# Rotary partners by ScalarE's transfers between partitions instead of a permutation product

## The edit

For each q/k chunk ScalarE issues eight transfers, each of 16 partitions x 512 values (32 KB), from the normalised chunk into the buffer rope, with neighbouring quarters exchanged. The signs move from the permutation matrix into the sine table. The products, their PSUM bank and the waits for it go. VectorE multiplies the fetched partners by the sine in place. A chunk's transfers are issued behind ScalarE's work on block 6, 9, 10, 12 or 13, after waiting for the normalised chunk.

```diff
-TURN_IN = {7: 0, 10: 1, 11: 2}
+PARTNERS_BEHIND = {6: 0, 9: 1, 10: 2, 12: 3, 13: 4}
...
-            def rotate(c, turns):
-                pe.wait_ge(znorm, c + 1)
-                pe.wait_ge(mod_set, GROUPS1 + turns)
-                if c:
-                    pe.wait_ge(rot_read, c)
-                pe.matmul(psum[:, 6, :], con[:, C_ROT:C_ROT + P], z[:, c, 0:T_L], start=True, stop=True).then_inc(rot_done, 1)
...
-                        if t == 1:
-                            rotate(QK - 2, N_MID - 1)
...
-                        if c == 2 and b in TURN_IN:
-                            rotate(TURN_IN[b], sum(at < b for at in MID_TURN))
...
-                    rots = sum(at <= b for at in TURN_IN)
-                    if rots and b < N_IN - 1:
-                        pe.wait_ge(rot_read, rots)
...
-            rotate(QK - 1, N_MID - 1)
...
-            pe.wait_ge(rot_read, QK)
...
+            def fetch_partners(c):
+
+                act.wait_ge(znorm, c + 1)
+                if c >= 2:
+                    act.wait_ge(qk_ready, c - 1)
+                run = HD // 4
+                for r in range(PARTNER_RUNS):
+                    act.dma_start(rope[run * r:run * (r + 1), c % 2, 1, :], z[run * (r ^ 1):run * (r ^ 1) + run, c, 0:T_L]).then_inc(partners_in[c % 2], 16)
...
+                if b in PARTNERS_BEHIND:
+                    fetch_partners(PARTNERS_BEHIND[b])
...
             def place_turn(c):
-                v.wait_ge(rot_done, c + 1)
-                v.tensor_tensor(rope[:, c % 2, 1, :], psum[:, 6, :], con[:, C_SIN:C_SIN + T_L], ALU.mult).then_inc(rot_read, 1)
+                v.wait_ge(partners_in[c % 2], 16 * PARTNER_RUNS * (c // 2 + 1))
+                v.tensor_tensor(rope[:, c % 2, 1, :], rope[:, c % 2, 1, :], con[:, C_SIN:C_SIN + T_L], ALU.mult).then_inc(turned_by_sin, 1)
                 settle()
-                v.wait_ge(rot_read, c + 1)
+                v.wait_ge(turned_by_sin, c + 1)
                 v.tensor_tensor(z[:, c, 0:T_L], rope[:, c % 2, 0, :], rope[:, c % 2, 1, :], ALU.add).then_inc(qk_ready, 1)
```

More of the change, by code:

```diff
@@ L90 @@
 IN_KINDS = [("a", 0), ("g", 0), ("a", 1), ("g", 1), ("k", 0), ("a", 2), ("g", 2), ("q", 1), ("q", 2), ("a", 3), ("g", 3), ("q", 3), ("q", 4), ("v", 0)]
+PARTNER_RUNS = P // (HD // 4)
 QK_BLOCK = [b for b, (kind, _) in enumerate(IN_KINDS) if kind in "kq"]
@@ L123 @@
 V_END = V_SINK + HEADS
-C_ID, C_SEL, C_ROT, C_MASK, C_IOTA, C_SUM, C_COS, C_SIN, C_AT = 0, 128, 130, 258, 898, 1026, 1028, 1540, 2052
+C_ID, C_SEL, C_MASK, C_IOTA, C_SUM, C_COS, C_SIN, C_AT = 0, 128, 130, 770, 898, 900, 1412, 1924
 C_END = C_AT + CAND
@@ L295, in build @@
         scaled = sem("scaled"); h_ready = sem("h_ready"); lin_act = sem("lin_act"); lin_dve = sem("lin_dve"); spread = sem("spread")
-        znorm = sem("znorm"); rd_set = sem("rd_set"); rd_turned = sem("rd_turned"); rd_laid = sem("rd_laid"); root_summed = sem("root_summed"); root_inverse = sem("root_inverse"); rooted = sem("rooted"); rot_done = sem("rot_done"); rot_read = sem("rot_read"); qk_ready = sem("qk_ready"); sc_done = sem("sc_done")
+        znorm = sem("znorm"); rd_set = sem("rd_set"); rd_turned = sem("rd_turned"); rd_laid = sem("rd_laid"); root_summed = sem("root_summed"); root_inverse = sem("root_inverse"); rooted = sem("rooted"); partners_in = [sem("partners_in0"), sem("partners_in1")]; turned_by_sin = sem("turned_by_sin"); qk_ready = sem("qk_ready"); sc_done = sem("sc_done")
         sc_read = sem("sc_read"); mx_ready = sem("mx_ready"); ex_done = sem("ex_done"); p_ready = sem("p_ready"); tp_done = sem("tp_done")
@@ L373, in _ @@
             sp.dma_start(x[:], x_in).then_inc(ld_x, 16)
-            sp.dma_start(con[:, 0:C_ROT], consts[:, 0:C_ROT]).then_inc(ld_sel, 16)
+            sp.dma_start(con[:, 0:C_MASK], consts[:, 0:C_MASK]).then_inc(ld_sel, 16)
             for j in range(1, N_LEAD):
@@ L379, in _ @@
                 sp.dma_start(ring[:, at % RING], wblk[at]).then_inc(ring_in[at % RING], 16)
-            for dst, src in ((con[:, C_ROT:], consts[:, C_ROT:]), (kc, kctx), (vc, vctx)):
+            for dst, src in ((con[:, C_MASK:], consts[:, C_MASK:]), (kc, kctx), (vc, vctx)):
                 sp.dma_start(dst, src).then_inc(ld_con, 16)
@@ L1951, in constants @@
     quarter = HD // 4
[L1952 to L1958, removed]
     q, k = np.arange(P)[:, None], np.arange(P)[None, :]
@@ L1971, in constants @@
     con[:, C_COS:C_COS + T_L] = np.cos(ang)
-    con[:, C_SIN:C_SIN + T_L] = np.sin(ang)
+    first = (np.arange(P) % (2 * quarter) < quarter)[:, None]
+    con[:, C_SIN:C_SIN + T_L] = np.where(first, -np.sin(ang), np.sin(ang))
     return con
```

## What the kernel has to compute

```python
def rot(t, cc, ss):
    t1, t2 = t[..., :AXIS_FREQS], t[..., AXIS_FREQS:]      # AXIS_FREQS = 16
    return jnp.concatenate([t1 * cc - t2 * ss, t2 * cc + t1 * ss], axis=-1)
...
z = h @ w_in                                # q, k, v and conv input in one projection
q = apply_axial_rope(rms_norm(q, q_norm), cos, sin)
k = apply_axial_rope(rms_norm(k, k_norm), cos, sin)
attn = latent_attention(q, k, v, ctx_kv[0], ctx_kv[1], attn_sink)
conv = conformer_conv(u, conv_dw, conv_dw_b, conv_ln_g, conv_ln_b, conv_pw)
x = x + g1 * (jnp.concatenate([attn, conv], axis=-1) @ w_out)
x = x + g2 * peer(rms_norm(x, norm2) * (1.0 + sc2) + sh2)  # 16384 experts
```

## Where the time went without the edit

| | |
|---|---|
| time, median of 3 runs | 1734.19 us (1733.57 to 1737.68) |
| profiled execution: its own time | 1735.71 us |
| profiled execution: its span | 1733.9 us |
| granted TensorE clock, mean | 0.984 |
| TensorE busy | 1656.7 us, 96% |
| VectorE busy | 1554.1 us, 90% |
| ScalarE busy | 865.3 us, 50% |
| GpSimd busy | 653.9 us, 38% |

### Its profile

One profiled execution on the slowest core, in us unless ns is written; L12 is line 12 of the kernel. 1 busy time (PEld: TensorE's weight loads), 2 busy tenths in 40 slices (PEclk: granted clock), 3 DMA queues, 4 the chain that ended last, 5 costly groups with the idle time before them and its releaser, 6 DMA issues.

```text
span 1733.9 us, 29686 instructions
## 1 busy us (share of the span) xinstructions
PE 1656.7 (96%) x9219; PEld 1388.4 (80%) x9219; DVE 1554.1 (90%) x3207; ACT 865.3 (50%) x2431; POOL 653.9 (38%) x644
## 2 busy tenths in 40 slices
PE   6999989999947999999999999999999999999997
PEld 4566658866636888899998899999989999998896
DVE  3887863499999998999999999999999999999998
ACT  3222583337788994444444444444444444444444
POOL 0000000044558993444444444344444444444442
PEclk9999999999978999999999999999999999999999
DMA  9343202211136779999999999999999999999996
GB/s 358 123 147 120 74 4 85 74 49 61 49 122 206 201 222 349 401 396 403 412 394 393 404 406 397 410 403 401 404 396 397 398 412 389 401 402 404 391 395 216
DMA packets 129315, 505.90 MB, mean 292 GB/s; under 512 B 9184, under 2 KB 64096, under 8 KB 79968
## 3 DMA queue, kind: packets, MB, share of 16 engines
q0 software_dynamic: 36864, 268.45, 38.4%
q1 hardware_dynamic: 92096, 236.49, 36.8%
q10 hardware_dynamic: 288, 0.13, 0.0%
HBM read 477.18 MB, written 25.10 MB: 290 GB/s over the span
## 4 chain that ended last, share of the span: by engine, by line
DVE 36%; DMA 22%; issue 19%; PE 17%; ACT 2%; POOL 1%; DVEq 1%; SPq 0%; POOLq 0%; ACTq 0%
DMA slab<-table,ixr 21%; DVE slab L1755 9%; PE psum L501 7%; DVE slab L1705 5%; DVE ulo L1646 5%; PE psum L739 3%; DVE slab L1745 3%; DVE vlo L1732 2%; DVE slab L1709 2%; DVE slab L1740 2%; PE psum L502 2%; DVE wlo L1728 1%; POOL slab L1886 1%; DVE slab L1560 1%; DMA slab<-wblk 1%
## 5 line engine op out<-in xcount | busy, mean ns | idle before, releaser
L1886 POOL DMA_INDIRECT slab<-table,ixr x256 | 422.0, 1649 | 605.1 <-DVE slab L1755 554.2
L851 PE MATMUL psum<-hhi,uhi 128*128 128x384 f32 x1008 | 339.1, 336 | 2.4 <-issue 2.1
L851 PE MATMUL psum<-hhi,ulo 128*128 128x384 f32 x1008 | 338.2, 335 | 0.0
L851 PE MATMUL psum<-hlo,uhi 128*128 128x384 f32 x1008 | 337.6, 335 | 0.0
L1755 DVE SCALAR_TENSOR_TENSOR slab<-slab,cf 128x1024 f32<-128x1024 f32 x252 | 323.2, 1282 | 15.4 <-DVE slab L1755 1.6
L1745 DVE SCALAR_TENSOR_TENSOR slab<-slab,h2tok 128x1024 f32<-128x1024 f32 x256 | 312.0, 1219 | 27.5 <-DMA slab<-table,ixr 27.3
L865 PE MATMUL psum<-vhi,whi 128*128 128x512 f32 x762 | 297.6, 391 | 3.1 <-DVE wlo L1728 3.1
L865 PE MATMUL psum<-vhi,wlo 128*128 128x512 f32 x762 | 300.0, 394 | 0.0
L865 PE MATMUL psum<-vlo,whi 128*128 128x512 f32 x762 | 299.8, 393 | 0.0
L501 PE MATMUL psum<-slab 128*128 128x512 f32 x464 | 239.1, 597 | 2.9 <-ACT slab L932 1.7
L1206 ACT CAST whi<-slab 128x384 fp32r<-128x384 f32 x127 | 65.3, 514 | 307.1 <-DVE slab L1740 307.1
(11 more groups left out here) (243 smaller groups left out, 2775.4 us busy)
## 6 DMA issues: line engine op xcount, KB each, us to landing
slab<-ublk SPq DMA_DIRECT2D x64, 1024.0 KB, 9.2
slab<-vtab SPq DMA_DIRECT2D x63, 1024.0 KB, 9.0
slab<-wblk SPq DMA_DIRECT2D x90, 512.0 KB, 4.5
g_dram<-slab SPq DMA_DIRECT2D x11, 1984.0 KB, 9.2
slab<-g_dram SPq DMA_DIRECT2D x31, 704.0 KB, 8.8
slab<-table,ixr POOLq DMA_INDIRECT x256, 10.1
slab<-slab SPq DMA_DIRECT2D x42, 64.0 KB, 10.8
x<-x_in SPq DMA_DIRECT2D x1, 2560.0 KB, 9.8
```

What stands on the lines that cost most here:

```text
L851: last = pe.matmul(psum[:, b, 0:ND], w[:, c, :], m[:, c, :], start=(m_ == 0), stop=(m_ == 3 * DC - 1))
L1886: pool.indirect_dma_start(out=rows[:, sl % GR, :], out_offset=None, in_=table, in_offset=bass.IndirectOffsetOnAxis(ap=ixr[:, half, half_co ...
```

## On the chip

New time over old: 1.0064, so slower.

The changed kernel takes 1743.53 us (median of 6 runs, 1741.09 to 1748.19) against 1732.22 us of the kernel before (6 runs); the ratio is 1.0064 with a 95% interval of 1.0043 to 1.0085, so about 11 us slower, at least 7.4 us. The profiled execution took 1743.32 us, its span is 1741.4 us, 7.5 us more than the 1733.9 us of before.

The account below looks back on a forecast made before the run. The prediction took TensorE to bound the kernel where the change acts. Stalls of 4.5 and 3.6 us at chunks 3 and 4, less 2 us gained, plus 2 us competition, gave +8 us: 1742 us, range 1736 to 1748.

Parts of the forecast that it names:

- The length of a fetch: Partners of one chunk: eight ScalarE issues at 0.40 us plus 1.6 us landing, at least 4.8 us; competition 1 us more.
- the 1 us of competition: Chunks 3 and 4: landings compete with the weight blocks' transfers, estimated at 1 us more for each of the two.
- The start of the fetch for chunk 3: Issues follow ScalarE's root of chunk 4, ending at 179.74; partners in at about 184.5, so VectorE stands 4.5 us.
- The first three chunks and the gain from the products: VectorE's later idle time absorbs chunks 0 to 2; TensorE gains 3.4 us, about 2 us reaching VectorE before the stalls.
- Passing it on: Stages behind the attention's start: they follow in order and should pass the delay of +8 us on whole.
- +8 us: Whole kernel: 8.1 us of stalls at chunks 3 and 4, less 2 us gained, plus 2 us competition, giving 1742 us.
- The strongest way to the other side: Issues overlap, landings hide behind the taps, VectorE hardly waits; the products' 3.4 us gain remains: 1730 us, no own chance.
- The other rival: Unread-transfers run: occupying ScalarE 5 us a chunk or slowing weight blocks causes most of the loss, 1738 us or more; no chance.

## Afterwards

### Why the prediction was right, and which of its terms were off

The main cause of the slowdown: at the last two q/k chunks (chunks 3 and 4) VectorE stands for the transfers, 6.54 and 5.77 us, where it had stood 1.04 and 0.49 us for a product on TensorE. That adds 10.78 us in a place where VectorE's order (last taps, last normalisation, masks) leads straight into the attention. Two places in VectorE's order serve below to say how far a kernel is: the inverse root of chunk 4, which VectorE takes just before it turns chunk 3 (178.76 us before, 177.37 us in the changed kernel), and the marker, its mean for the convolution's norm just behind the first masks of the attention (199.49 us before, 207.53 us in the changed kernel, 8.04 us late). With only these two chunks back on products, the kernel took 1729.67 us, ratio 0.9985 (0.9974 to 0.9995) to the kernel before, instead of 1.0064.

**The length of a fetch.** The prediction took eight issues at 0.40 us, one landing of 1.6 us and 1 us for competition with the weight blocks, 5.8 us in all. The traces show 6.44 us (177.69 to 184.13) and 6.47 us (191.37 to 197.84). The sum was close because two terms missed to opposite sides. A row of eight issues took 5.04 us, 0.63 us each, not 3.2 us, and the last of them began 4.43 us behind the first (191.37 to 195.80); the single issue at the end of the attention, from which 0.40 us was read, was no measure for a row. From that last issue's start the landing took 2.0 us, not 2.6 us; no run shows the 1 us of competition. That the issues are the larger part was shown by halving them: with four issues of 64 KB in place of eight of 32 KB, the same bytes, the row took 2.48 us, the two waits 4.01 and 3.25 us, and the ratio to the kernel before was 1.0039 instead of 1.0064.

The Trainium skill, "DMA: Bandwidth & Descriptors", section "Issuing engines are not separate DMA queues", says that the sequencer's time to start a DMA is usually small beside the DMA itself. For one transfer the trace has about 0.6 us of issuing against 2.0 us from the issue's start to the landing; for a row of eight, 4.43 us of 6.47 us went by before the last issue had even begun, so here the issuing was the larger part. The section "Rules for kernel authors" of that page advises merging many small transfers into a large one; the run with half as many issues agrees, with 5.05 us less of wait at the last two chunks.

**The start of the fetch for chunk 3.** The prediction let the issues begin when ScalarE's square root for chunk 4 has ended. They began 0.07 us after it had started (177.62 and 177.69 us): the issues run beside the activation and wait only for their turn in the order. This made the wait about 0.7 us shorter than the prediction's rule would. That the fetch has to stand behind this root is a choice of the changed kernel: chunk 3 was normalised by 171.66 us and lay for 6.03 us while ScalarE waited for VectorE. As an estimate from these rows, issues placed ahead of the root, behind the copy that ends at 172.63 us, would be through just as the root starts, and the partners would be in at about 179 us instead of 184.13. No run here does this; it would leave the wait at chunk 4, whose issues begin as soon as the chunk is normalised.

**The first three chunks and the gain from the products.** The prediction held that VectorE's later idle time takes up the waits of the first three chunks whole, and that of 3.4 us gained on TensorE about 2 us reach VectorE's order ahead of the stalls. Both terms were too small, to opposite sides. With neither product nor transfer VectorE reaches the inverse root of chunk 4 at 174.79 us, 3.97 us earlier than before. With transfers for the first three chunks it is there at 176.92 us where the last two have products, and at 177.37 us in the changed kernel. So these three fetches cost 2.1 to 2.6 us of the lead, out of 10.9 to 11.5 us that VectorE stands for them, and 1.39 us of lead were left in the changed kernel (178.76 to 177.37).

**What stood in no term: TensorE's clock.** In the kernel before, the first matmuls of the attention run at half the clock; the section on the hardware has the rows. In the changed kernel TensorE idles for longer, but the clock is back sooner behind the first mask: within 5 us of it (199.24 us; 1.00 from 204 us on) where the kernel before took about 6 us (190.07 us; 1.00 from 196 us on). From the first mask to the marker the kernel before takes 9.42 us and the changed one 8.29 us. So the sum in the trace is 10.78 us of waits, 0.22 us less of other time between the inverse root and the first mask, 1.39 us less for the earlier arrival, 1.13 us less for the clock, in all the 8.04 us by which the marker is late. That the prediction's +8 us met this is in part luck.

**Passing it on.** The prediction said that later stages pass the delay on whole. In the profiled executions they nearly do, early or late. Against the kernel before the marker is 8.04 us late and the span 7.5 us longer in the changed kernel, 3.59 us late and 4.1 us longer with four issues for a chunk, 5.36 us early and 6.0 us shorter with products for the last two chunks, and 8.46 us early and 8.7 us shorter with no partner at all. The ratio of the timed runs means about 11 us, with 7.4 us at the lower end. Most of the 3.5 us between that and the traces is the profiled execution of the kernel before, which took 1735.71 us where the median of its six runs is 1732.22; why it was slower is open. The kernel with no partner shows the same to the other side: its profiled execution took 1727.05 us, the fastest of ten whose median is 1731.07, and the ten give a ratio of 0.9996 (0.9983 to 1.0008).

The strongest way to the other side that was named, issues that overlap and landings hidden behind the taps, did not happen: the chain of waits has the issues one behind the other. The other rival, that the transfers disturb ScalarE or the weight blocks, is ruled out as the cause of the loss: with the same 40 issues added to the kernel before and read by nobody, the time was 1734.13 us, ratio 1.0002 (0.9989 to 1.0015).

### What to carry to other kernels

A transfer between partitions in place of a short product must be counted as a row: issues times the time of one issue in a row, plus one landing. Here that was seven issues at 0.63 us and 2.0 us from the eighth's start to its landing, 6.5 us, against 0.86 to 1.12 us on TensorE. It costs little where the reader has slack later, as in the first three chunks, and in full in the last ones before a stage that waits for all of them. Lay out the data so that the exchanged runs are long before giving up on it, place the issues right behind the data's being ready and not behind other work in the issuing engine's order, and mix both ways by place. A price for an issue is read from a row of issues, not from a lone one.

### What the runs showed of the hardware

TensorE's granted clock can fall from the upper to the lower of its two levels (2.4 and 1.2 GHz, 1.00 and 0.50 in the rows) just at the handover from the projection to the attention. Windows of the kernel before (stretch, us; busy us of PE, PEld, DVE, ACT, POOL; granted clock; DMA share; GB/s):

```profile
186.00:188.00 2.00, 1.39 (x9) 0.88 (x8) 1.92 (x3) 1.88 (x6) 0.00 (x0) 1.00 0.50 131
188.00:190.00 2.00, 1.17 (x7) 0.79 (x8) 1.38 (x2) 0.73 (x1) 0.00 (x0) 0.78 1.01 401
190.00:192.00 2.00, 1.70 (x14) 1.24 (x12) 1.40 (x10) 0.45 (x3) 0.00 (x0) 0.50 0.61 254
...
194.00:196.00 2.00, 2.00 (x5) 0.97 (x5) 1.68 (x9) 0.79 (x3) 0.00 (x0) 0.51 0.00 0
196.00:198.00 2.00, 2.00 (x8) 1.04 (x8) 0.00 (x0) 1.80 (x7) 0.00 (x0) 1.00 0.00 0
```

and of the kernel with products for the last two chunks only, which comes to the same place about 3 us earlier:

```profile
183.00:185.00 2.00, 1.39 (x12) 1.25 (x11) 1.97 (x3) 1.59 (x6) 0.00 (x0) 1.00 0.28 86
185.00:187.00 2.00, 1.17 (x8) 0.42 (x8) 1.40 (x3) 1.10 (x1) 0.00 (x0) 1.00 1.00 397
187.00:189.00 2.00, 1.42 (x18) 1.17 (x17) 1.75 (x12) 0.31 (x2) 0.00 (x0) 1.00 0.73 303
```

and one of the changed kernel, in which the clock is on its way back:

```profile
202.00:204.00 2.00, 2.00 (x11) 1.21 (x9) 1.88 (x8) 0.46 (x3) 0.00 (x0) 0.78 0.00 0
```

TensorE is about as busy in the first two (1.39 and 1.17 us in the two stretches of 2 us ahead of the scores), but the clock goes to 0.50 in one and stays at 1.00 in the other; why is open. The same 16 matmuls of the second scores take 2.93 us at half the clock and 1.58 us at full clock. TensorE's timeline has them in the kernel before, in the changed kernel (with the first scores ahead of them) and in the kernel with products for the last two chunks only:

```profile
190.76 2.93 PE L653 MATMUL psum<-slab 64*128 64x256 f32 x16 [0.30 <-DVE mx L1421]
```

```profile
191.40 1.23 PE L641 MATMUL psum<-slab 64*128 64x128 f32 x8 [7.99 <-DVE slab L1364]
199.93 2.93 PE L641 MATMUL psum<-slab 64*128 64x256 f32 x16 [7.30 <-DVE mx L1420]
```

```profile
187.90 1.58 PE L652 MATMUL psum<-slab 64*128 64x256 f32 x16 [0.58 <-DVE mx L1438]
```

From the first mask to the marker it is 9.42 us before, 8.29 us changed, 6.91 us in the kernel with products for the last two chunks. So up to 2.5 us of that kernel's lead at the marker is the clock's, not the removed products', in the one execution of each that was profiled. In the changed kernel TensorE had idled 7.99 us ahead of the first scores and 7.30 us behind them, the clock stood at 0.50 from 186 to 202 us, and it was back at 1.00 from 204 us on. The Trainium skill, "TensorE: Matmul & The Clock Gate", Part 1, says that the throttled state is the default and that activity releases it. The changed kernel agrees: the clock stood at 0.50 through the idle time and came back behind matmuls without a gap from 199.93 us on.
